# Up projections of a transformer's feed-forward layers by seven block products in place of eight, in rounds of four tiles

## The chip, the cores and the metric

One Trainium2 chip, of which the kernel uses one core. The metric is the time of one execution on the device in microseconds. The engines go by the names of the profile: PE (TensorE) multiplies matrices, DVE (VectorE), ACT (ScalarE) and POOL (GpSimd) work element by element, SP only issues DMA transfers. SBUF is the core's working memory, PSUM the memory into which PE writes.

## What is computed

One step of a two-layer trunk, in float32, for 128 context tokens and 512 latent tokens, which the kernel handles side by side as 640 columns. Each layer is a feed-forward half step, a mixer (attention in layer 0, retention in layer 1) and a second feed-forward half step; so there are four feed-forwards (0 to 3 below). The part that the change touches:

```python
def _modulate(x, mod, s, g):
    h = _rms_norm(x, g)
    return h * (1 + mod[:, :, 3 * s + 1]) + mod[:, :, 3 * s]

def _swiglu(h, w13, w2):
    a, b = jnp.split(h @ w13, 2, axis=-1)
    return (jax.nn.silu(a) * b) @ w2

def _ffn_sublayer(x, mod, s, g, w13, w2):
    return x + 0.5 * mod[:, :, 3 * s + 2] * _swiglu(_modulate(x, mod, s, g), w13, w2)

# mod = silu(cond) @ ada_w[l] + ada_b[l]: nine vectors of 1024 per layer and stream
# D_MODEL = 1024, FFN_DIM = 2816, DEPTH = 2
```

`h @ w13` is the up projection, the product with `w2` the down projection. The 18 modulation vectors need `ada_w`, 2 x 1024 x 9216 numbers, 128 rows or columns of which (512 KB) are called a block below.

## The kernel before

Every large product is made three times over, to keep float32 accuracy: both operands are split into a high part (rounded to the type that PE takes at full speed) and a low part, the rest. PE adds high x high, high x low and low x high. Activations lie transposed: `x` and `h2` hold 8 row tiles (k) of 128 x 640, `h2` with high and low part.

**Weights.** SP loads blocks of 128 x 1024 into a ring of four (`raw`); ACT copies each to its high part, DVE subtracts for the low part (`split` and `split_lo`, L1015), both into the ring `w2`. The counter `wt_lo` tells that a block is ready, `wt_free` that PE is done with it.

**A feed-forward** (`ffn` of each engine) works in rounds of 8, 8 and 6 tiles of 128 rows of the hidden layer. An up tile takes two blocks, one of a, one of b; per tile PE runs 8 k x 2 x 3 x 2 halves of 320 columns = 96 matmuls (`ch_tiles`, L1570; the first tile of a feed-forward by `halves`, L1621, one half of the tokens first, while `h` is still being made). ACT takes SiLU of a out of PSUM (L695), DVE multiplies with b (L1175), ACT copies the high part of g (L697), DVE makes its low part (L1179). Two tiles alternate between two halves of PSUM. After the tiles of a round, eight down tiles (`ch_tile`, L1555) turn the round's g into an addition to x, which DVE makes (`add_to_x`, L1137), m by m.

**Modulation vectors.** The first two are made by PE at the start (L1707), from blocks that the queues of POOL and ACT load; transposes by PE (L1716) turn their rows into columns. The other 16 are made by DVE during feed-forwards 0 to 2: two multiply-and-sum operations per block (`ada_rows`, L1035), placed by the table `ADA_PLAN`; POOL issues the loads into a ring of four.

**The norm** before each sub-layer is made in two halves of the tokens: squares (ACT, POOL), sum (PE), scale (POOL, DVE), broadcast (PE), then eight chunks per half: DVE (L1086), ACT, and the low part by DVE (L1092) or, for odd k, POOL (L508). In the last round the last down tiles are split by halves (`half_tile`, L1632), so that the first half's norm begins while PE works at the second.

Every engine has its own hand-written list; counters are the only tie between them, and an engine that waits for one doesn't look ahead.

## Time and profile before

| | us |
|---|---|
| median of 3 runs | 3154.81 (3152.64 to 3156.49) |
| the profiled execution, its own time | 3154.19 |
| its span in the profile | 3152.5 |
| PE busy | 3064.1 |
| DVE busy | 1483.8 |
| ACT busy | 883.7 |
| POOL busy | 334.2 |

A row of the profile gives the line of the kernel, the engine, the operation, what it writes and reads, how often, the busy time of all together and the mean of one. Matmuls overlap: one of 320 columns is shown with 309 ns, but 8064 of them take 1186.3 us, so the time per matmul is the busy time over the count. On the other engines, too, an operation starts some 0.08 us before the end shown for the one ahead.

### The profile page before, as it was taken

How to read it: one execution, taken by the hardware profiler on the slowest of the kernel's cores; microseconds unless marked ns; L12 is line 12 of the kernel's file. 1: busy time of each engine (PE TensorE's matmuls, PEld its weight loads, DVE VectorE, ACT ScalarE, POOL GpSimd, SP SyncE). 2: the span in 40 equal slices, each digit the busy share in tenths (PEclk: the TensorE clock that was granted, in tenths of full speed). 3: DMA queues.
4: the chain of work that ended last, by engine and by line, in shares of the span. 5: the costliest groups of instructions: out<-in, count | busy, mean ns of one | idle time of the engine just before them, and what ended most of it. 6: DMA issues, size and time to landing. Idle time of an engine off the chain costs nothing.

```text
span 3152.5 us, 47694 instructions
## 1 busy us (share of the span) xinstructions
PE 3064.1 (97%) x19048; PEld 2836.2 (90%) x19048; DVE 1483.8 (47%) x2472; ACT 883.7 (28%) x1354; POOL 334.2 (11%) x453
## 2 busy tenths in 40 slices
PE   8999999989998999999999999999999998999998
PEld 4999999978778999999999998788686976999998
DVE  4665625246757655537642536252533426332323
ACT  3212124244444212123212124222222223222222
POOL 0000002110003000002000002020302004000001
PEclk9999999999999999999999999999999999999999
DMA  6444322211012444323432323112121220222222
GB/s 242 159 161 139 135 73 81 84 53 38 28 54 101 153 142 155 131 80 107 150 131 67 107 80 99 67 61 81 54 74 54 94 67 27 80 74 73 75 73 74
DMA packets 84916, 297.78 MB, mean 94 GB/s; under 512 B 10240, under 2 KB 14624, under 8 KB 83872
## 3 DMA queue, kind: packets, MB, share of 16 engines
q1 hardware_dynamic: 58912, 206.78, 19.3%
q0 software_dynamic: 19680, 72.36, 7.1%
q10 hardware_dynamic: 6176, 16.54, 1.4%
q8 instruction: 108, 1.77, 0.2%
q14 instruction: 40, 0.33, 0.0%
HBM read 288.15 MB, written 7.49 MB: 94 GB/s over the span
## 4 chain that ended last, share of the span: by engine, by line
PE 91%; DVE 5%; ACT 1%; issue 1%; DMA 1%; POOL 1%; SPq 0%; POOLq 0%; ACTq 0%; DVEq 0%
PE ps L1570 38%; PE ps L1555 28%; PE ps L1761 12%; PE ps L1632 2%; PE ps L2033 2%; PE ps L1621 2%; PE ps L2042 2%; PE ps L1818 1%; PE ps L1786 1%; PE ps L2021 1%; PE ps L1801 1%; DMA x<-in_xT 1%; DVE tmp_u L1086 1%; DVE h L1092 1%; POOL tmp_q L475 1%
## 5 line engine op out<-in xcount | busy, mean ns | idle before, releaser
L1570 PE MATMUL ps<-h,w 128*128 128x320 f32 x8064 | 1186.3, 309 | 3.0 <-DVE w L1015 3.0
L1570 PEld LDWEIGHTS ps<-h,w 128*128 128x128 f32 x8064 | 1184.7, 188 | 3.3 <-issue 3.3
L1555 PE MATMUL ps<-g,w 128*128 128x320 f32 x4752 | 702.4, 309 | 2.3 <-DVE g L1524 1.5
L1555 PEld LDWEIGHTS ps<-g,w 128*128 128x128 f32 x4752 | 699.6, 188 | 3.1 <-issue 2.0
L1015 DVE TENSOR_TENSOR w<-raw,w 128x1024 fp32r<-128x1024 f32 x383 | 468.5, 1243 | 286.0 <-ACT w L626 276.0
L1761 PE MATMUL ps<-w,h 128*128 128x512 f32 x1620 | 374.5, 391 | 4.8 <-ACT rv L956 3.1
L626 ACT ACTIVATE w<-raw 128x1024 fp32r<-128x1024 f32 x210 | 219.3, 1060 | 548.1 <-PE ps L1555 446.9
L1761 PEld LDWEIGHTS ps<-w,h 128*128 128x128 f32 x1620 | 302.3, 188 | 70.0 <-issue 6.8
L1175 DVE TENSOR_TENSOR tmp_g<-tmp_s,ps 128x640 f32<-128x640 f32 x88 | 72.3, 821 | 605.4 <-ACT tmp_s L695 605.4
L695 ACT ACTIVATE tmp_s<-ps 128x640 f32<-128x640 f32 x88 | 62.0, 704 | 853.9 <-PE ps L1570 848.5
L1035 DVE CUSTOM_DVE_ANT_0 prod<-ada,crow 128x1024 f32<-128x1024 f32 x256 | 298.4, 1219 | 0.0
L1555 PE MATMUL ps<-h,w 128*128 128x320 f32 (+1 forms) x1440 | 217.3, 311 | 4.2 <-DVE rk L1444 3.1
L1555 PEld LDWEIGHTS ps<-h,w 128*128 128x128 f32 x1440 | 213.0, 188 | 6.7 <-issue 5.1
L633 ACT ACTIVATE w<-raw 128x1024 fp32r<-128x1024 f32 x173 | 173.5, 1045 | 95.2 <-PE ps L1555 95.2
L1137 DVE SCALAR_TENSOR_TENSOR x<-ps,gate,x 128x128 f32<-128x128 f32 (+1 forms) x168 | 84.8, 546 | 235.2 <-PE ps L1555 235.2
L475 POOL TENSOR_TENSOR tmp_q<-tmp_q 128x320 f32<-128x320 f32 (+1 forms) x62 | 79.5, 1283 | 877.5 <-ACT tmp_q L650 875.2
L451 POOL DMA_DIRECT2D ada<-in_ada x132 | 70.0, 531 | 881.2 <-DVE acol L1035 866.9
L1621 PE MATMUL ps<-h,w 128*128 128x320 f32 x576 | 98.2, 322 | 21.4 <-DVE h L1092 21.4
L1179 DVE TENSOR_TENSOR g<-tmp_g,g 128x640 f32 (+1 forms) x88 | 72.6, 825 | 92.1 <-ACT g L697 92.1
L1621 PEld LDWEIGHTS ps<-h,w 128*128 128x128 f32 x576 | 86.6, 191 | 30.7 <-DVE h L1092 24.9
L1632 PE MATMUL ps<-g,w 128*128 128x320 f32 x624 | 96.4, 312 | 0.0
L1632 PEld LDWEIGHTS ps<-g,w 128*128 128x128 f32 x624 | 92.3, 188 | 1.0
(201 smaller groups left out, 1977.1 us busy)
## 6 DMA issues: line engine op xcount, KB each, us to landing
raw<-in_ws SPq DMA_DIRECT2D x383, 512.0 KB, 3.6
ada<-in_ada POOLq DMA_DIRECT2D x132, 512.0 KB, 3.8
ada<-in_ada ACTq DMA_DIRECT2D x6, 1024.0 KB, 16.9
rst<-in_state ACTq DMA_DIRECT2D x4, 1024.0 KB, 4.7
out_new_state<-rsx ACTq DMA_DIRECT2D x8, 512.0 KB, 2.6
x<-in_xT SPq DMA_DIRECT2D x1, 2560.0 KB, 26.0
crow<-in_crow POOLq DMA_DIRECT2D x2, 1024.0 KB, 5.2
rows<-in_rpb POOLq DMA_DIRECT2D x8, 128.0 KB, 2.3
```

The costliest lines, as they stand in the source:

```text
L475: pool.tensor_tensor(acc_sq, acc_sq, new_sq, ALU.add).then_inc(sq_add, 1)
L626: act.activation(w2[:, slot, 0, :], raw[:, slot, :], ACT.Copy).then_inc(wt_hi, 1)
L633: act.activation(w2[:, slot, 0, :], raw[:, slot, :], ACT.Copy).then_inc(wt_hi, 1)
L1015: dve.tensor_tensor(w2[:, slot, 1, :], raw[:, slot, :], w2[:, slot, 0, :].bitcast(fp32), ALU.subtract).then_inc(wt_lo, 1)
L1035: dve.tensor_tensor_reduce(prod[s], ada[:, slot, :], crow[:, s, :], 1.0, 0.0, ALU.mult, ALU.add, acol[:, k, s:s + 1]).then_inc(ada_op, 1)
L1137: ins = dve.scalar_tensor_tensor(part(xn[:, m, :]), part(pair(pr)), g[:, m, st:st + 1], part(xn[:, m, :]), ALU.mult, ALU.add)
L1179: dve.tensor_tensor(g2[:, at, 1, :].rearrange("p o t -> p (o t)"), tmp_g[:, u % 2, :], g2[:, at, 0, :].rearrange("p o t -> p (o t)").bitca ...
L1555: mm = pe.matmul(pair_half(pr, half, width), w2[:, slot, wi, at:at + cols], rhs(k, ri)[:, half * width:(half + 1) * width], start=(k == 0 ...
L1570: mm = pe.matmul(pair_half(pr, half), w2[:, n % RING, wi, k * P:(k + 1) * P], h2[:, k, ri, half * HT:(half + 1) * HT], start=(k == 0 and w ...
L1621: mm = pe.matmul(pair_half(pr, h), w2[:, n % RING, wi, k * P:(k + 1) * P], half_of(h2[:, k, ri, :], h), start=(k == 0 and wi == 0 and ri = ...
L1632: mm = pe.matmul(pair_half(pr, h), w2[:, slot, wi, at:at + P], half_of(rhs(k, ri), h), start=(k == 0 and wi == 0 and ri == 0), stop=(k == ...
L1761: mm = pe.matmul(ps[:, bank_of(t), :], ones_tile(src(k, ri), t), w2[:, n % RING, wi, kk * 512:(kk + 1) * 512], start=(k == 0 and ri == 0 a ...
```

## The change

**Seven products.** In 76 of the 88 up tiles the pair of a and b tiles is taken as a 2 x 2 block matrix: a and b above each other, each cut into its first and last four k. `h` is cut likewise, k by the two halves of the tokens. Strassen's scheme (in Winograd's form) gives the four results by seven products of 4 k x 3 matmuls instead of eight: 84 matmuls. Its left-hand sides are three quarters of the weights as they are and four sums of them (`left_sums`, POOL, into `w2s`); each of the seven gets a high part by ACT (`left_high`) and a low part by DVE (`left_low`) of 128 x 512. Its right-hand sides are three combinations of `h`'s quarters in the new buffer `e2` and one in place of a quarter of `h2` (`t_values`, `quadrant_values`, `t_high`, `t_low`), made once per feed-forward; until they are there, 4, 4, 2 and 2 tiles (`CLASSIC`) are made the old way. The results are put together from PSUM: ACT copies two, DVE makes four additions, POOL one, all on 320 columns; SiLU, product, high and low part of g are made by halves of the tokens.

**Ring of weights.** `w2` is now used as eight half slots. Product m of the next tile takes the half slot that product m-1 of the present tile leaves (`weight_slots`, `wait_slot`).

**Rounds** are (4, 4, 4, 4, 2, 4). g has room for four tiles; down blocks are packed full (22 per feed-forward, not 24). The first two down tiles start without the last k (`first_two`). `MH`, from which tile on the last round goes by halves, is 4 except for the first entry.

**Modulation.** The tables `ADA_UP` and `ADA_DN` put the blocks: mostly one per up tile in feed-forwards 0 to 2, four or five per down phase; the ring has two slots.

**Start.** x is loaded first, in four parts; the scale vector is made before the shift vector, and its transposes, sums and one broadcast go between PE's matmuls for the other; `keep_warm` is gone; odd low parts of the first norm go to POOL.

**Layout.** Buffers of the mixers move into `e2` and `g2`; nothing else changes there.

The diff, cut to its core: the tables, then `left_sums` and the loop of POOL, `seven_products` of DVE, and that of PE.

```diff
-ROUNDS = (8, 8, 6)
+ROUNDS = (4, 4, 4, 4, 2, 4)
+CLASSIC = (4, 4, 2, 2)
-ADA_RING = 4
+ADA_RING = 2
-ADA_PLAN = [[(2, 4), (5, 7), (None, None)], [(8, 10), (11, 13), (None, None)],
-            [(14, 16), (None, 17), (None, None)], [(None, None)] * 3]
+ADA_UP = [[1, 3, 2, 2] + [1] * 18, [1, 3, 2, 2] + [1] * 18, [0, 1] + [1] * 16 + [1, 1] + [1] * 2, [0] * FT]
+ADA_DN = [[4, 5, 5, 5, 1, 2], [4, 4, 4, 4, 0, 0], [4, 4, 4, 4, 1, 0], [0] * 6]
-MH = [5, 5, 4, 5, 5, 4, 5]
+MH = [5, 4, 4, 4, 4, 4, 4]
...
+            def left_sums(q, r, u):
...
+                wait_slot(pool, q, product(q, f, 1))
+                pool.tensor_tensor(s1, quarter(n + 1, 0), quarter(n + 1, 1), ALU.add).then_inc(left_sum, 1)
...
+                pool.tensor_tensor(s2, s1, quarter(n, 0), ALU.subtract).then_inc(left_sum, 1)
...
+                pool.tensor_tensor(s4, quarter(n, 1), s2, ALU.subtract).then_inc(left_sum, 1)
...
+                pool.tensor_tensor(s3, quarter(n + 1, 0), quarter(n, 0), ALU.subtract).then_inc(left_sum, 1)
...
+                        if f >= CLASSIC[q]:
+
+                            pool.wait_ge(v_done, seventh(q, f) + 1)
+                            pool.tensor_tensor(tmp_g[:, f % 2, HT:T], swu[:, f % 2, 0, :], swu[:, f % 2, 1, :], ALU.add
+                                               ).then_inc(c22_done, 1)
...
+            def seven_products(q, r, u):
...
+                before = u and f > CLASSIC[q]
+                if before:
+                    first_half_out(f - 1, n - 2)
+                if not last:
+                    left_low(q, r, u + 1, 0)
+                if before:
+                    first_half_low(f - 1, u - 1)
+                ada_blocks(ADA_UP[q][f])
+                if not last:
+                    left_low(q, r, u + 1, 1)
...
+                dve.tensor_tensor(u2, u2, up1, ALU.add).then_inc(u2_done, 1)
...
+                dve.tensor_tensor(tmp_s[:, s, HT:T], u2, up2, ALU.add).then_inc(c12_done, 1)
...
+                dve.tensor_tensor(v, v, up3, ALU.add).then_inc(v_done, 1)
...
+            def seven_products(q, r, u):
...
+                multiply(0, 0, lambda k, ri: h2[:, k, ri, 0:HT], True)
+                multiply(1, 2, t_of(0), True)
+                multiply(2, 1, t_of(1), True)
+                pe.wait_ge(p_copied, 2 * sg + 2)
+                multiply(3, 2, lambda k, ri: h2[:, 4 + k, ri, HT:T], False)
+                multiply(4, 3, t_of(2), True)
+                pe.wait_ge(p_copied, 2 * sg + 1)
+                multiply(5, 0, lambda k, ri: h2[:, 4 + k, ri, 0:HT], False)
+                pe.wait_ge(v_done, sg + 1)
...
+                multiply(6, 3, lambda k, ri: h2[:, k, ri, HT:T], False)
...
-            keep_warm(17)
```

The seven products are called P0 to P6 below, in the order of the `multiply` lines.

DVE in an up tile of feed-forward 0, before: two splits, product, low part, then modulation (`prod`).

```order
L1015 TENSOR_TENSOR w_52<-raw,w_52 128x1024
L1169 REGISTER_ALU
L1015 TENSOR_TENSOR w_52<-raw,w_52 128x1024
L1173 ISA
L1175 TENSOR_TENSOR tmp_g<-tmp_s,ps 128x640
L1179 ISA
L1179 TENSOR_TENSOR g_84<-tmp_g,g_84 128x640
L1028 ISA
L1035 ISA prod_57,acol<-ada,crow 128x1024
```

DVE in a middle tile now (L1454 is `left_low` of the next tile, L1569, L1577 and L1584 are u2, c12 and v of this one; the other low halves and the eight operations' rest stand before and after):

```order
L1454 TENSOR_TENSOR w_55<-raw,w_55 128x512
L1554 TENSOR_TENSOR g_87<-tmp_g,g_87 128x320
L1317 ISA prod_60,acol<-ada,crow 128x1024
L1317 ISA acol 128x1
L1317 ISA ada,acol<-ada,crow 128x1024
L1317 ISA acol 128x1
L1454 TENSOR_TENSOR w_55<-w2s,w_55 128x512
L1569 TENSOR_TENSOR swu<-swu,ps 128x320
L1454 TENSOR_TENSOR w_55<-w2s,w_55 128x512
L1577 TENSOR_TENSOR tmp_s<-swu,ps 128x320
L1454 TENSOR_TENSOR w_55<-w2s,w_55 128x512
L1584 TENSOR_TENSOR swu<-swu,ps 128x320
```

The additions that PE waits for stand behind the modulation products and between low halves of the next tile.

POOL in an up stretch of feed-forward 0, before: only loads of blocks.

```order
L451 DMA ada<-in_ada 128x1024
L450 REGISTER_ALU
L451 ISA
L451 DMA ada<-in_ada 128x1024
L450 REGISTER_ALU
```

POOL in one middle tile now:

```order
L587 DMA ada<-in_ada 128x1024
L657 TENSOR_TENSOR w2s<-raw 128x512
L661 TENSOR_TENSOR w2s<-w2s,raw 128x512
L664 TENSOR_TENSOR w2s<-raw,w2s 128x512
L666 TENSOR_TENSOR w2s<-raw 128x512
L695 TENSOR_TENSOR tmp_g<-swu 128x320
```

Five operations on two SBUF inputs each have come to POOL, the last of them between DVE's v and the product that DVE makes of its result.

PE at the start, before (L1707 modulation, L1600 sums, L1716 transposes, L1607 broadcast, L1586 warming, L1621 the first up tile):

```order
L1707 MATMUL ps<-ada,sc 2x512 x8
L1707 MATMUL ps<-ada_85,sc 2x512 x24
L1600 MATMUL ps<-ones,tmp_q 80x1 x8
L1716 MATMUL ps<-ident,acc 128x2 x16
L1607 MATMUL ps<-hdiag,ones 128x320 x2
L1586 MATMUL ps<-ident 128x128 x17
L1621 MATMUL ps<-h_50,w_52 128x320 x96
```

And now (L2204, L2028, L2194, L2035 and L2049 are the same in turn):

```order
L2204 MATMUL ps<-ada,sc 2x512 x4
L2204 MATMUL ps<-ada_88,sc 2x512 x18
L2028 MATMUL ps<-ones,tmp_q 80x1 x8
L2204 MATMUL ps<-ada_88,sc 2x512 x2
L2194 MATMUL ps<-ident,acc 128x2 x8
L2204 MATMUL ps<-ada_88,sc 2x512 x6
L2035 MATMUL ps<-hdiag,ones 128x320
L2204 MATMUL ps<-ada_88,sc 2x512 x2
L2035 MATMUL ps<-hdiag,ones 128x320
L2194 MATMUL ps<-ident,acc 128x2 x8
L2049 MATMUL ps<-h_50,w_55 128x320 x96
```

Half of the transposes, the sums and a broadcast stand between the modulation matmuls.

## Rows read from the trace of the kernel before

**Rows 1.** The page: busy shares, and tenths in 40 slices.

```profile
PE 3064.1 (97%) x19048; PEld 2836.2 (90%) x19048; DVE 1483.8 (47%) x2472; ACT 883.7 (28%) x1354; POOL 334.2 (11%) x453
...
PE   8999999989998999999999999999999998999998
...
DVE  4665625246757655537642536252533426332323
```

**Rows 2.** Feed-forwards by window: length, busy PE PEld DVE ACT POOL, clock, DMA.

```profile
73.00:523.00 450.00, 449.04 (x3066) 448.71 (x3064) 248.30 (x363) 101.96 (x120) 35.81 (x53) 1.00 0.38 130
980.00:1440.00 460.00, 456.02 (x3098) 455.16 (x3098) 252.52 (x374) 107.97 (x131) 39.47 (x59) 1.00 0.39 132
1440.00:1900.00 460.00, 456.04 (x3092) 454.39 (x3092) 221.01 (x320) 112.42 (x143) 30.25 (x42) 1.00 0.32 107
2700.00:3140.00 440.00, 439.84 (x3001) 439.35 (x2999) 133.07 (x161) 97.19 (x114) 12.18 (x10) 1.00 0.22 70
```

**Rows 3.** Groups by line and shape: count | busy us, mean ns | idle before.

```profile
L1570 PE MATMUL ps<-h,w 128*128 128x320 f32 x8064 | 1186.3, 309 | 3.0 <-DVE w L1015 3.0
...
L1035 DVE CUSTOM_DVE_ANT_0 prod<-ada,crow 128x1024 f32<-128x1024 f32 x256 | 298.4, 1219 | 0.0
L626 ACT ACTIVATE w<-raw 128x1024 fp32r<-128x1024 f32 x210 | 219.3, 1060 | 548.1 <-PE ps L1555 446.9 <-PE ps L1761 96.7 <-PE ps L1621 2.5
...
L1175 DVE TENSOR_TENSOR tmp_g<-tmp_s,ps 128x640 f32<-128x640 f32 x88 | 72.3, 821 | 605.4 <-ACT tmp_s L695 605.4
...
L1137 DVE SCALAR_TENSOR_TENSOR x<-ps,gate,x 128x512 f32<-128x512 f32 x84 | 62.3, 742 | 0.0
...
L1137 DVE SCALAR_TENSOR_TENSOR x<-ps,gate,x 128x128 f32<-128x128 f32 x84 | 29.5, 351 | 235.2 <-PE ps L1555 235.2
...
L650 ACT ACTIVATE tmp_q<-x 128x320 f32<-128x320 f32 x46 | 21.2, 469 | 63.6 <-DVE x L1115 54.0 <-POOL tmp_q L475 8.2 <-DVE tmp_q L1257 0.7
L1035 DVE DVE_READ_ACCUMULATOR2_ANT acol<- 128x1 f32 x256 | 21.0, 82 | 0.0
```

**Rows 4.** Single lines, inputs in SBUF: ns min/median/max of one.

```profile
L1015 DVE TENSOR_TENSOR w<-raw,w x383: 1210/1219/1850, 41.3 to 3123.7; 128x1024 fp32r<-128x1024 f32 x192
...
L1482 DVE TENSOR_TENSOR rg<-rg x20: 677/682/1733, 2053.8 to 2629.8; 128x512 f32<-128x512 f32 x20
...
L508 POOL TENSOR_TENSOR h<-tmp_u,h x40: 847/880/1271, 526.1 to 2685.5; 128x320 fp32r<-128x320 f32 x40
...
L607 POOL TENSOR_TENSOR rg<-rg,ron x36: 1260/1267/1302, 2043.1 to 2626.8; 128x512 f32<-128x512 f32 x36
```

**Rows 5.** DVE and POOL in order of time: start us, length us.

```profile
538.41 1.83 DVE L1015 TENSOR_TENSOR w<-raw,w 128x1024 fp32r<-128x1024 f32 x1
540.16 0.54 DVE L1086 SCALAR_TENSOR_TENSOR tmp_u<-x,amul,ps 128x320 f32<-128x320 f32 x1
...
538.28 0.88 POOL L508 TENSOR_TENSOR h<-tmp_u,h 128x320 fp32r<-128x320 f32 x1 [2.88 <-ACT h L670]
539.70 1.26 POOL L508 TENSOR_TENSOR h<-tmp_u,h 128x320 fp32r<-128x320 f32 x1 [0.54 <-ACT h L670]
...
2267.91 1.29 DVE L1482 TENSOR_TENSOR rg<-rg 128x512 f32<-128x512 f32 x2
```

**Rows 6.** The start, in order of time: start us, length us.

```profile
18.40 22.48 PE L1707 MATMUL ps<-ada,sc 128*2 128x512 f32 x52 [1.12 <-DMA ada<-in_ada]
...
41.15 1.90 ACT L736 ACTIVATE acc<-ps 2x1024 f32<-2x1024 f32 x2
...
42.20 6.05 PE L1716 MATMUL ps<-ident,acc 2*128 2x2 f32 x32
...
58.73 14.32 PE L1621 MATMUL ps<-h,w 128*128 128x320 f32 x96
```

**Rows 7.** DMA issues: count, size of one, us from issue to landing.

```profile
x<-in_xT SPq DMA_DIRECT2D x1, 2560.0 KB, 26.0
```

**Rows 8.** What ended PE's idle time before L1621: us in all, times.

```profile
  DVE h L1092: 46.3, 42
```

More of the change, by code:

```diff
@@ L305, in build @@
         rpos = over("rpos", 8, end)
+        rsx = over("rsx", 2 * DV, end)
         rtmp = rope_tmp
@@ L673, in norm_tail @@
                             norm_sq(KD - 1, nn, ready, 1)
+                        if not nn and h and k == 0:
+                            split(2, 2)
                     if nn and l is None and h == 0:
@@ L1038, in ada_out @@
[L1038 to L1051 removed]
+                    slot = slot_of(n)
```

919 lines of the change are left out of this document (648 added, 271 removed).

## The prediction, made before the changed kernel ran

> **What bounds the kernel now.** First the page's busy shares: PE 3064.1 of 3152.5 us, DVE 1483.8, POOL 334.2 [rows 1]. Then the four feed-forward stretches by window: in each PE is busy for 99 to 100% of the time, at a granted clock of 1.00, while DVE is busy 248.3 of 450 us in the first, 252.5 and 221.0 of 460 in the next two, and 133.1 of 440 in the last; POOL is under 9% everywhere [rows 2]. So nothing but matmuls sets the time there, and whatever removes matmuls pays in full as long as no other engine becomes late. Third, the price list by line [rows 3] and, for what two engines do to each other, the spread of durations of two-input operations [rows 4] and a stretch of DVE and POOL side by side [rows 5]. Last the first 73 us, where PE waits [rows 6, 7], and who keeps the first tiles waiting later on [rows 8].
>
> **What is removed.** An up tile of 96 matmuls costs 96 x 0.147 = 14.1 us (1186.3 us for 8064 [rows 3]); by seven products it is 84, 12.35 us. 12 of the 88 tiles stay as they are (4, 4, 2, 2), 76 change: 76 x 12 x 0.147 = **134 us off** PE. Down projections keep their number of matmuls, the weights their traffic.
>
> **What DVE does for it.** Per changed tile: seven low halves of 128x512 (0.61 us from start to start, 1.29 for two [rows 5]), eight operations on 320 columns, and in feed-forwards 0 to 2 one block of modulation weights. A 320-column operation takes about 0.41 us: 0.82 for 640 columns less 0.33 us for 320 of them [rows 3]. A block is two products and two reads, (298.4 + 21.0) us / 128 = 2.5 us [rows 3]. Sum: 4.3 + 3.3 + 2.5 = 10.1 us, 7.6 without a block, where before it was 2 x 1.15 + 2 x 0.75 = 3.8 and the block. Alone that fits into 12.35. ACT makes seven high halves (half of 1.06 us and a little) and six operations of 320 columns (0.47) [rows 3]: some 7 us, never late in total.
>
> **What POOL does, and the term that decides.** POOL gets four sums of 128x512 per tile (1.27 us each by its product of that size) and one of 128x320 (0.88) [rows 4]. It did no arithmetic in an up stretch before. The side-by-side stretch shows that this isn't free for DVE: its 1024-column split started at 538.41, while POOL's operation ran from 538.28 to 539.16, and took 1.83 us, not 1.22: it ended 1.08 after POOL's. POOL's next, started at 539.70, took 1.26 instead of 0.88: it ended 0.72 after DVE's. DVE's operation with one input in PSUM, started beside it at 540.16, took its usual 0.54 [rows 5]. So an operation of DVE with both inputs in SBUF and one of POOL go one after the other, each holding the other off for its length less 0.13 us; extremes of 1.85 and 1.27 us are in the spread of both lines [rows 4]. Holds: DVE 0.55 (512 columns), 0.35 (320), 1.1 (1024); POOL 1.15 and 0.75.
> The Trainium skill has this as a rule (SBUF, "Who interferes with whom"): a DVE instruction with two SBUF inputs contends with a GpSimd instruction that reads SBUF, under an exclusive lock. By that rule the modulation product, with both inputs in SBUF, is held off as well. On the splits the trace agrees (1.83 for 1.22 us); on the modulation product no run here shows it.
>
> Now one middle tile of a round in feed-forwards 0 to 2, from the end of DVE's addition v (the last product P6 may start) to the next v. Of DVE's fifteen operations eleven and both modulation products have all inputs in SBUF; only four read PSUM. POOL's sums for tile f+1 can't start earlier than their weight slot, which is free when a product of tile f ends: at 3.6, 5.4, 7.1 and 8.9 us. Walk: low 4 to 0.68; POOL's sum for the second half to 1.43; low 5 to 1.98; product with SiLU to 2.4; ACT's copy to 2.9; low of g to 3.4; low 6 to 4.2; POOL's s1 to 5.3, beside DVE's addition from PSUM, but the multiplication behind it waits, to 5.66; s2 to 6.8; low 0 to 7.4; s4 to 8.5; low of g to 8.9; first modulation product to 10.0; s3 to 11.15; second to 12.2; low 1, u2, low 2, c12, low 3, v: 15.3. PE would be done at 12.4. Bounds: 10.1 + 0.6 (waits for ACT and for itself) + 5.35 (every hold on top) = 16.0 above; below, 12.8, the sum of all holds. I take **15.0**, near the walk, since some of its ties will fall the other way: 2.6 us of PE idle per middle tile, more than the 1.75 that the tile saves.
> - Middle tiles: two in each of four full rounds, in three feed-forwards: 24 x 2.6 = **+62**.
> - First tile of rounds 1 to 5 (15 tiles): DVE comes out of the down phase late. Per down tile it has 0.93 us for x (two operations of 0.35 and 0.74 [rows 3], overlapped) and 2.5 for a block, against 24 x 0.147 = 3.5 on PE; from the first down tile's end, 6.2 us into the phase, it has 4 x 2.5 + 8 x 0.93 + 7 x 0.61 + 4 holds of 1.15 = 26.3 to do and ends at 32.5, PE at 28.2: 4.3 late. Then the same contention: s4 done at 6.6, first modulation product 7.6, s3 8.8, second 9.9, then low 1 to v: 13.0 instead of 10.6. 15 x 2.3 = **+34**.
> - Last tile: no sums for a next one, so one hold of 0.75 is left and DVE needs 10.1 + 0.6 + 0.75 = 11.4 us: nothing.
> - Feed-forward 3 has no blocks. The same walk gives 12.8: 14 tiles x 0.4 = **+6**.
> - The four combined right-hand sides, once per feed-forward: nine DVE operations of 1280 columns, twice 0.82 less the fixed part = 1.45 us each, 13 us, and three of POOL (1280/512 x 1.27 = 3.2 us each). Where four tiles stay (0, 1) they land before the first down block's split: DVE reaches it some 4 us after PE; then x and the first tile lag, 8 us each. Where two stay, ACT's copies and v of the first changed tile are late: 7 us with blocks (2), 4 without (3). **+27**, between 10 and 45.
> - Six rounds for three: 24 more x additions per feed-forward hide under PE (0.93 of 3.5 us). After the two-tile round only 12 matmuls (1.8 us) cover the chain out, multiply, copy, low of 2.5 to 3 us: 4 x 1 = **+4**. Five blocks per down phase in feed-forward 0: m=5's x is late by 0.7, the tile behind by 0.7 more: **+4**.
> - Norms behind a feed-forward: the half round that covers the first half's chain is 7.1 us of PE, not 7.9. PE already waits 46.3 us for h over all of them [rows 8]; I add **+3** (0 to 6).
> - Start: PE begins the first tile at 58.7, though its modulation products end at 40.9 [rows 6]. 6.05 us of transposes, the scale and the shift lie between, and 17 warming matmuls. Now the scale's transposes (3 us) and the statistics lie inside the products, so that behind them come a copy of the row (half of 1.90), the shift's 3 us of transposes and one chunk's copy and low half (1.4): 41 + 5.4 = 46 to 47. Chunks arrive every 1.1 us, so the tile ends near 66 instead of 73.05. x (26.0 us to land [rows 7]) now goes first and delays the blocks: −10 to +3, I take **−7**.
> Sum: −134 + 62 + 34 + 6 + 27 + 4 + 4 + 3 − 7 = −1. The profiled execution took 3154.19 us, as good as the median of 3154.81: **3154 us**.
>
> **The rivals.** (1) The holds cost half. For: a modulation product, a custom operation, never met POOL in this trace and may not be held off; then s3 falls beside it. Middle tile 13.8, first tile 12: 24 x 1.2 + 15 x 1 less: 3110 us. Against: its inputs are two SBUF tiles, like those of the split.
> (2) PE stays the bound: POOL's sums fall into DVE's pauses. Then 62, 34 and 6 vanish: 3052. Against: the sum of holds alone, 12.8, is above 12.35, and DVE has no pauses with a block to do.
> (3) Slower: POOL and DVE on one path. Each hold comes on top (16.0), the lag of a first tile adds 1 us, the right-hand sides cost 45: +24 +15 +18: 3211. It decides from 15.0 upwards, the tile length at which the sum is zero. For: DVE takes its operations in order, and each wait delays all behind it.
> That the products aren't fewer is excluded: the instruction order counts 84 per tile.
>
> **How the numbers follow.** Forecast 3154 (3125 to 3185) 0.47; (1) 0.22; (2) 0.10; (3) 0.21. Half of (2) and the far end of (3) left out: **3075 to 3205**. 0.2% is 6.3 us, about what a measurement can tell from no change. Of the forecast's 0.47, 0.14 are faster, 0.17 the same, 0.16 slower. Faster 0.14 + 0.22 + 0.10 = 0.46; same 0.17; slower 0.37.
>
> **What would show it.** PE's matmul groups shorter by 134 us of busy time, but PE idle some 130 us more, with DVE's v and low halves as releasers, in feed-forwards 0 to 2 and hardly in 3. DVE's 512-column lows well above 0.68 us in the mean, POOL's sums above 1.27. The time between P6 of two middle tiles: 15.0 (0 to 2), 12.8 (3). If lows stay at 0.68 us, or feed-forwards 0 to 2 gain as much as 3, the deciding term is wrong. If the modulation product's mean stays 1.22 us, rival (1) holds.

## The result, and the profile of the changed kernel

| | before | changed |
|---|---|---|
| median of the runs, us | 3153.76 (3152.64 to 3156.49) | 3235.78 (3234.15 to 3237.37) |
| profiled execution, span us | 3152.5 | 3235.3 |
| ratio to before | | 1.0261, 95% interval 1.0247 to 1.0275 |

The changed kernel is 2.6% slower, 82 us, and lies above the range of the prediction. Its page, to be held against [rows 1]:

```profile
PE 3001.2 (93%) x18102; PEld 2743.4 (85%) x18102; DVE 2234.2 (69%) x3520; ACT 1132.9 (35%) x2058; POOL 983.4 (30%) x856
...
PE   7999988998998899988899998999999999799998
...
DVE  4899988335756999987998987443352524877766
```

TensorE did lose matmuls, 946 of 19048 (76 x 12 by the seven products, 34 with `keep_warm`), but its busy time fell by 63 us only and it stands idle for 234 us instead of 88. In the first three feed-forwards VectorE is mostly at 8 or 9 tenths where it was mostly at 5 to 7. A full round of four tiles by windows, in the first, the third and the fourth feed-forward (length, busy PE PEld DVE ACT POOL, clock, DMA), for [rows 2]:

```profile
153.20:214.30 61.10, 53.63 (x337) 52.61 (x338) 56.84 (x78) 25.83 (x50) 27.94 (x22) 0.94 0.36 121
...
1712.00:1771.00 59.00, 54.11 (x353) 53.06 (x352) 51.49 (x77) 21.26 (x40) 18.52 (x17) 0.97 0.40 134
2836.00:2887.00 51.00, 50.93 (x346) 50.54 (x346) 33.72 (x51) 15.84 (x31) 18.28 (x13) 1.00 0.20 63
```

In the first two VectorE is busy for 87 to 93% of the time and TensorE waits; in the last TensorE is busy throughout. The only work that the fourth lacks is the modulation products. The groups by line (count | busy us, mean ns | idle before), for [rows 3] and [rows 4]:

```profile
L2090 PE MATMUL ps<-h,w 128*128 128x320 f32 x3648 | 616.2, 325 | 112.1 <-DVE swu L1584 86.1
...
L1454 DVE TENSOR_TENSOR w<-w2s,w 128x512 fp32r<-128x512 f32 x304 | 260.5, 863 | 24.5 <-POOL w2s L661 12.7 <-POOL w2s L664 8.7
L1317 DVE CUSTOM_DVE_ANT_0 prod<-ada,crow 128x1024 f32<-128x1024 f32 x128 | 204.3, 1596 | 4.4 <-DMA ada<-in_ada 3.5
L1317 DVE CUSTOM_DVE_ANT_0 ada<-ada,crow 128x1024 f32<-128x1024 f32 x128 | 203.6, 1591 | 4.4
```

The seven products (L2090) wait for v (L1584, the addition that the last product of a tile needs) for 86 us. A low half takes 0.86 us in the mean where its median is 0.68, a modulation product 1.59 where it took 1.22. One middle tile shows why. VectorE, from one v to the next (start us, length us):

```profile
272.04 0.47 DVE L1584 TENSOR_TENSOR swu<-swu,ps 128x320 f32<-128x320 f32 x1
...
273.18 1.37 DVE L1449 TENSOR_TENSOR w<-raw,w 128x512 fp32r<-128x512 f32 x1
...
277.13 1.08 DVE L1548 TENSOR_TENSOR tmp_g<-tmp_s,tmp_g 128x320 f32<-128x320 f32 x1
...
278.75 1.56 DVE L1554 TENSOR_TENSOR g<-tmp_g,g 128x320 fp32r<-128x320 f32 x1
280.23 2.31 DVE L1317 CUSTOM_DVE_ANT_0 prod<-ada,crow 128x1024 f32<-128x1024 f32 x1
...
282.59 2.19 DVE L1317 CUSTOM_DVE_ANT_0 ada<-ada,crow 128x1024 f32<-128x1024 f32 x1
...
287.51 0.48 DVE L1584 TENSOR_TENSOR swu<-swu,ps 128x320 f32<-128x320 f32 x1
```

And GpSimd beside it:

```profile
276.51 1.36 POOL L657 TENSOR_TENSOR w2s<-raw 128x512 f32<-128x512 f32 x1 [1.99 <-PE ps L2090]
278.24 1.72 POOL L661 TENSOR_TENSOR w2s<-w2s,raw 128x512 f32<-128x512 f32 x1 [0.38 <-PE ps L2090]
...
282.06 1.63 POOL L666 TENSOR_TENSOR w2s<-raw 128x512 f32<-128x512 f32 x1 [0.60 <-PE ps L2090]
```

An operation of VectorE with both inputs in SBUF that meets one of GpSimd's is longer by 0.6 to 1.1 us: 1.56 and 1.08 instead of 0.49, 2.31 and 2.19 instead of 1.22, 1.37 instead of 0.69. In all 4.4 us in this tile, which is 15.5 us long where 84 matmuls need 12.35. Of the 4.4 the four weight sums make 3.7; the 1.37 meets GpSimd's addition of v's half.

Where the 82 us lie, from the starts of the stages on TensorE in the profiled executions (us; a feed-forward after the first is counted from its second tile, and what lies ahead of it goes to the stretch before; e2, e5 and e15 are runs told of below: without most of GpSimd's sums, with eight products in every tile, and the best version):

| stretch | before | e5 | changed | e2 | e15 |
|---|---|---|---|---|---|
| up to the first tile | 58.7 | 54.9 | 55.7 | 55.9 | 56.8 |
| feed-forward 0 | 488.0 | 506.1 | 526.9 | 473.0 | 499.8 |
| first mixer | 437.9 | 436.0 | 440.2 | 442.3 | 438.8 |
| feed-forward 1 | 477.0 | 481.9 | 502.6 | 457.9 | 473.9 |
| feed-forward 2 | 473.9 | 478.3 | 504.5 | 451.6 | 478.2 |
| retention | 752.4 | 751.5 | 754.4 | 753.7 | 753.5 |
| feed-forward 3 | 464.6 | 468.1 | 451.0 | 438.0 | 437.7 |

### The profile page after: what moved, and what is told of

It is laid out like the page before. It is cut to its first block, busy times and chain, and to the rows that moved or that the text cites. A ratio compares the mean times of both kernels' runs of the same rounds, so it can differ in the third digit from the quotient of the medians.

```text
span 3235.3 us, 47601 instructions
## 1 busy us (share of the span) xinstructions
PE 3001.2 (93%) x18102; PEld 2743.4 (85%) x18102; DVE 2234.2 (69%) x3520; ACT 1132.9 (35%) x2058; POOL 983.4 (30%) x856
## 4 chain that ended last, share of the span: by engine, by line
PE 61%; DVE 22%; issue 9%; ACT 4%; POOL 3%; DMA 1%; DVEq 0%; POOLq 0%; ACTq 0%
PE ps L2090 14%; PE ps L2124 13%; PE ps L2256 11%; PE ps L1988 10%; DVE w L1454 3%; DVE prod L1317 3%; PE ps L2528 2%; POOL tmp_q L610 2%; PE ps L2537 2%; DVE w L1449 1%; DVE x L1423 1%; PE ps L2313 1%; PE ps L2281 1%; DVE ada L1317 1%; PE ps L2049 1%
## 5 line engine op out<-in xcount | busy, mean ns | idle before, releaser
L2090 PE MATMUL ps<-h,w 128*128 128x320 f32 x3648 | 616.2, 325 | 112.1 <-DVE swu L1584 86.1
L2090 PEld LDWEIGHTS ps<-h,w 128*128 128x128 f32 x3648 | 575.7, 199 | 136.1 <-DVE swu L1584 97.2
L2090 PE MATMUL ps<-e,w 128*128 128x320 f32 x2736 | 426.0, 309 | 0.0
L2090 PEld LDWEIGHTS ps<-e,w 128*128 128x128 f32 x2736 | 407.7, 188 | 0.0
L1303 DVE TENSOR_TENSOR w<-raw,w 128x1024 fp32r<-128x1024 f32 x135 | 181.0, 1349 | 275.2 <-ACT w L820 274.5
L833 ACT ACTIVATE w<-w2s 128x512 fp32r<-128x512 f32 x304 | 189.6, 627 | 424.5 <-POOL w2s L657 201.6
L1454 DVE TENSOR_TENSOR w<-w2s,w 128x512 fp32r<-128x512 f32 x304 | 260.5, 863 | 24.5 <-POOL w2s L661 12.7
L1423 DVE SCALAR_TENSOR_TENSOR x<-ps,gate,x 128x128 f32<-128x128 f32 x352 | 175.5, 544 | 111.2 <-PE ps L2124 106.9
L820 ACT ACTIVATE w<-raw 128x1024 fp32r<-128x1024 f32 x135 | 140.6, 1059 | 229.9 <-PE ps L1988 128.2
L1988 PEld LDWEIGHTS ps<-h,w 128*128 128x128 f32 x1440 | 213.0, 188 | 5.4 <-issue 5.1
L1317 DVE CUSTOM_DVE_ANT_0 ada<-ada,crow 128x1024 f32<-128x1024 f32 x128 | 203.6, 1591 | 4.4
```

The costliest lines, as they stand in the source:

```text
L820: act.activation(w2[:, slot_of(n), 0, :], raw[:, slot, :], ACT.Copy).then_inc(wt_hi, 1)
L833: act.activation(left(q, f, m, 0), left_value(q, f, m), ACT.Copy).then_inc(left_hi, 1)
L1303: dve.tensor_tensor(w2[:, slot, 1, :], raw[:, n % RING, :], w2[:, slot, 0, :].bitcast(fp32), ALU.subtract).then_inc(wt_lo, 1)
L1317: dve.tensor_tensor_reduce(slot if s else prod0, slot, crow[:, s, :], 1.0, 0.0, ALU.mult, ALU.add, acol[:, k, s:s + 1]).then_inc(ada_op, 1)
L1423: ins = dve.scalar_tensor_tensor(part(xn[:, m, :]), part(pair(pr)), g[:, m, st:st + 1], part(xn[:, m, :]), ALU.mult, ALU.add)
L1454: dve.tensor_tensor(lo, left_value(q, f, m) if m else quarter(n, 0), hi, ALU.subtract).then_inc(left_lo, 1)
```

## The experiments

The theories. **A**: VectorE's list sets the tile in the first three feed-forwards, and what makes it too long is that GpSimd's sums hold it off. **B**: TensorE's lower clock after its idles costs something of its own; the prediction had no term for it. Rivals are named with each run. "v to v" is the time from one addition v of VectorE to the next, that is, the length of a tile. The first two take one party of the contention away.

**e1: without most of the modulation product.** Line 1317:

```diff
-dve.tensor_tensor_reduce(slot if s else prod0, slot, crow[:, s, :], 1.0, 0.0,
+dve.tensor_tensor_reduce((slot if s else prod0)[:, 0:8], slot[:, 0:8], crow[:, s, 0:8], 1.0, 0.0,
```

> The changed kernel with the modulation products of the feed-forwards' tiles (VectorE, line 1317) computed over 8 columns of 1024; the rest of each modulation vector is left out, all their transfers and waits stay. Theory A (the three tiles of a round in the first three feed-forwards are set by VectorE's sum, 15.3 us from v to v, because this product is in it and GpSimd's sums hold it at 1.59 us where it takes 1.22 alone): these feed-forwards then go like the fourth, v to v 12.8 us, full rounds 50.7 to 51 us instead of 58 to 61, and with 12 such rounds, the two-tile rounds and the down projections the time is 3100 to 3135 us. Theory B (the clock: TensorE at its lower level after idles of about 3.7 us adds some 50 us by itself): the lower level goes from 164 us to near the 50 us of the kernel before, which is part of the same gain. Rival C (the order of the work and the latency from PSUM to v set the tile, not VectorE's load): v to v stays at 14.5 us or more and the time at 3195 or more.

Measured: 3096.44 us (ratio to before 0.9817, 0.9801 to 0.9834), 4 us below A's range. v to v 12.9 in the middle tiles, rounds as in the fourth feed-forward; TensorE's time at the lower clock 72 instead of 164 us. Rival C is out. But a shorter list alone would do this too; it doesn't show the holds.

**e2: without most of GpSimd's weight sums.**

```diff
-s1, s2, s4, s3 = (left_value(q, f, m) for m in range(1, 5))
+s1, s2, s4, s3 = (left_value(q, f, m)[:, 0:8] for m in range(1, 5))
...
-dve.tensor_tensor(lo, left_value(q, f, m) if m else quarter(n, 0), hi, ALU.subtract)
+dve.tensor_tensor(lo, quarter(n, 0), hi, ALU.subtract)
```

(Not shown: GpSimd's other inputs are cut to 8 columns too, and ScalarE's high halves read the plain weights as well.)

> The changed kernel with GpSimd's four weight sums of each seven-product tile computed over 8 columns of 512, and their splits reading the plain weights instead (so the left sides of products 2 to 5 are left out), all waits and orders kept. It takes GpSimd's large reads away from beside VectorE and leaves VectorE's list as it is. Theory A with holds (VectorE's splits of 0.86 us in the mean and modulation products of 1.59 us fall to 0.68 and 1.22 us): per tile some 7 x 0.1 to 0.18 + 0.37, so 1.1 to 1.6 us off the 15.3 us from v to v, and with some 36 middle tiles and 12 last ones 3165 to 3190 us. Rival D (no hold between the two engines; the means are long for another reason): mean of the splits stays over 0.8 and the time is within 10 us of 3236.

Measured: 3070.87 us (0.9732, 0.9716 to 0.9748), 107 us below the middle of my expectation: v to v is 12.3 us in every tile, which is TensorE's own 84 matmuls. I had multiplied means (0.86 for 0.68), and a mean over all low halves hides that the holds of one tile add up to 4.4 us. VectorE keeps its whole list here, modulation products too. Its splits and products (ns min/median/max):

```profile
L1459 DVE TENSOR_TENSOR w<-raw,w x380: 675/685/720, 141.1 to 3014.2; 128x512 fp32r<-128x512 f32 x190
...
L1322 DVE CUSTOM_DVE_ANT_0 ada<-ada,crow x128: 1224/1225/2461, 81.0 to 1820.0; 128x1024 f32<-128x1024 f32 x128
```

The same lines of the changed kernel, for the maxima:

```profile
L1454 DVE TENSOR_TENSOR w<-w2s,w x304: 674/684/1804, 151.4 to 3177.9; 128x512 fp32r<-128x512 f32 x152
...
L1317 DVE CUSTOM_DVE_ANT_0 prod<-ada,crow x128: 1210/1219/3984, 76.8 to 1965.8; 128x1024 f32<-128x1024 f32 x128
```

Of the low halves that stood beside the sums (L1459) none is longer than 0.72 us any more, 1.80 before; those right behind v (L1454) still take up to 1.37, beside the one addition that GpSimd kept. Its two longest products (3.98 us) stand beside right-hand sums, which it kept too. This run is the changed kernel with TensorE as the bound, so the difference to it, taken over the times from v to v, says where the 163 us went: 24 middle tiles in feed-forwards 0 to 2 73.5; 16 last tiles 6.6; 10 passages from a full round to the next first tile 36.7; 3 passages over the two-tile round's down projection 17.7; the whole of feed-forward 3 6.5; from one feed-forward's last v to the next one's first 17.2; ahead of the first v 4.7.

**e4: another order of VectorE's list.**

```diff
-ada_blocks(ADA_UP[q][f])
 if not last:
     left_low(q, r, u + 1, 1)
...
 dve.tensor_tensor(v, v, up3, ALU.add).then_inc(v_done, 1)
+ada_blocks(ADA_UP[q][f])
```

> The changed kernel with each modulation product on VectorE moved from ahead of the tile's last gating multiply to just behind v; same work, another order. Theory A (the sum of VectorE's work sets the tile): v to v stays at 15.3 us and the time is 3225 to 3250 us. Rival C (latency: what stands between the arrival of the products and v sets the tile): v comes 1.2 to 1.6 us earlier in each of some 48 tiles and the time is 3160 to 3180 us.

Measured: 3255.07 us (1.032, 1.0303 to 1.0337), 5 us above what A gave. v to v is now 17 to 18, 14.7 to 16.2 and 13.8 to 14.0 within a round: some 46 to 47 us for three instead of 43.7. The product no longer delays its own tile's v but the next one's. The latency ahead of v isn't the cause; the sum is.

**e7: the sums on VectorE.** The run that decides between holds and lateness: if GpSimd's sums hurt because they came late, VectorE with four more operations must be worse; if they hurt by holding, better.

```diff
-if u + 1 < nf and f + 1 >= CLASSIC[q]:      # GpSimd
+if u + 1 < nf and f + 1 == CLASSIC[q]:
     left_sums(q, r, u + 1)
...
+dve.tensor_tensor(left_value(q, f, m), a, b, op).then_inc(left_sum, 1)   # ahead of low 1, 1, 2 and 3
```

> The changed kernel with the weight sums of the tiles after the first of each round taken from GpSimd and given to VectorE, between its other operations (4 more operations of 0.6 to 0.68 us in its list per tile); nothing is left out. Theory A with holds (VectorE's own work is 11.3 us per middle tile where GpSimd's sums are gone, and the holds cost it 4 us, more than the sums would cost on it): v to v falls from 15.3 to 13.5 to 14.2 us in the first three feed-forwards and stays at or under 12.8 in the fourth, and the time is 3140 to 3190 us, faster although VectorE has more to do. Rival H (the shortening of GpSimd's sums helped because they came too late for TensorE or ScalarE, VectorE's list being full by itself): four more operations lengthen the tile to 17 us or more, and the time is over 3290.

Measured: 3163.28 us (1.0035, 1.0021 to 1.005): 72 us faster than the changed kernel with more work on the engine that is the bound. v to v 14.0 in the first three feed-forwards, 12.3 in the fourth. VectorE there:

```profile
258.97 0.69 DVE L1473 TENSOR_TENSOR w2s<-w2s,raw 128x512 f32<-128x512 f32 x1
259.57 1.22 DVE L1317 CUSTOM_DVE_ANT_0 prod<-ada,crow 128x1024 f32<-128x1024 f32 x1
...
266.98 1.38 DVE L1449 TENSOR_TENSOR w<-raw,w 128x512 fp32r<-128x512 f32 x1
```

A sum costs 0.69 us on VectorE, less 0.08 of overlap, 2.4 for the four. On GpSimd it takes 1.36 to 1.72 and costs VectorE 0.6 to 1.1 in waiting, 3.7 for the four. The one operation that is still held (1.38) meets the one sum that stayed on GpSimd, of v's half. Theory A stands, rival H falls.

**e3, e8, e14: the clock.** TensorE in the changed kernel's round from 242.7 on (start us, length us, instruction group, [idle before]):

```profile
251.59 1.92 PE L2090 MATMUL ps<-h,w 128*128 128x320 f32 x12
257.19 5.24 PE L2090 MATMUL ps<-h,w 128*128 128x320 f32 x24 [3.68 <-DVE swu L1584]
262.27 3.68 PE L2090 MATMUL ps<-e,w 128*128 128x320 f32 x24
```

After 3.68 us of idle the next 24 matmuls take 5.24 us, and the 24 behind them 3.68: the granted clock is at its lower level of 1.2 GHz for 3.4 us, then at 2.4 again. 597 matmuls of 320 columns are spaced so, 66 us more than at full clock; in the kernel before it was 117 and 12 us. Time at the lower level: 164 us, 50 before (in each some 2 us of it behind the last instruction). Whether that costs the same in the end was tried by giving TensorE small matmuls ahead of the wait:

```diff
+if fill:
+    pe.wait_ge(up_free, FT * q + f + 2)
+    for _ in range(fill):
+        pe.matmul(ps[:, 4 * (1 - s) + 3, 0:P], ident, ident, start=True, stop=True, skip_group_check=True)
 pe.wait_ge(v_done, sg + 1)
```

With 20 of them:

> The changed kernel with 20 small matmuls (128x128 by 128 columns, into a PSUM bank that is free) put on TensorE ahead of its wait for v in the tiles of the first three feed-forwards that aren't the last of a round; nothing of the result is left out. Theory B (the clock falls because TensorE stands idle some 3.7 us for v in the second tile of a round, and the next 24 or so matmuls are then spaced at twice their time): the time at the lower level falls from 164 us to under 90, rounds of 58 to 61 us lose 1 to 1.5 us each where TensorE is late after the wait, and the time is 3195 to 3225 us, v to v staying at 15.3. Rival E (the lower clock costs nothing, because VectorE sets the round anyway and TensorE only waits less for v): the granted clock rises and the time stays at 3230 to 3240.

With 14, or 28 where the wait is 3.7 us:

> The changed kernel with small matmuls on TensorE ahead of its wait for v, as in the run with 20, but fewer than the wait is long: 14 (1.6 us) in the tiles of the first three feed-forwards that aren't the last of a round, 28 (3.3 us) where the wait is 3.7 us. Theory B (the clock is a cost of its own): time at the lower level falls from 164 us to under 90, and the time to 3185 to 3220 us. Rival E (where the clock falls VectorE sets the tile, so a slower TensorE only waits less): v to v stays at 15.3, the level's time falls as much, and the time stays within 8 us of 3236.

Measured: 3281.45 us (1.04, 1.0383 to 1.0417) and 3247.74 us (1.0303, 1.0285 to 1.032). The lower level fell to 86 us in both, as B says, and both were slower, as neither says. The traces tell why: one such matmul is two records 112 ns apart, so 20 took 4.6 us, 14 took 3.3 and 28 took 6.4, longer than the waits that they were to fill. I had counted 112 ns for one. Hence once more with half as many:

> The changed kernel with 7 small matmuls (1.6 us by the trace of the run with 14) ahead of TensorE's wait for v in the tiles of the first three feed-forwards that aren't the last of a round, 14 (3.1 us) where the wait was 3.7 us; shorter than each wait. Theory B (the clock is a cost of its own): time at the lower level falls from 164 us to 100 or less and the time to 3190 to 3222 us. Rival E (VectorE sets these tiles, TensorE at full clock only waits longer): the level's time falls as much, v to v stays at 15.3, and the time is 3228 to 3240.

Measured: 3221.83 us (1.0219, 1.0203 to 1.0234), 14 us less than the changed kernel, lower level 83 us. Middle tiles are as long as before, 15.3 us (the 24 together 0.1 us shorter): there E is right, VectorE sets them. The gain is in 16 last tiles, 12.0 to 12.2 for 12.0 to 13.0 and once 14.1 (10.2 us), in the passages between rounds (1.6 us in all), and ahead of the next feed-forwards' first v (4.8). So the clock costs at least 14 of the 163 us, in those tiles that TensorE itself sets. It isn't all of the clock: 373 matmuls are still spaced wide, 39 us more than at full clock. So 28 of the 54 us were taken away and half of that came back as time; the other half had stood inside waits for VectorE. What stayed, some 26 us more than before, was not tried.

**e5: eight products throughout, with everything else of the change.**

```diff
-CLASSIC = (4, 4, 2, 2)
+CLASSIC = (FT, FT, FT, FT)
```

(the loops over tiles by eight products now run in all rounds.)

> The changed kernel with no tile by seven products: all 88 tiles of the up projections by eight block products as in the kernel before, while the rounds of four tiles (4, 4, 4, 4, 2, 4), the new layout in SBUF and the new start stay. Theory A (all that was lost was lost in the seven-product tiles): the time is that of the kernel before less 3 us at the start, plus some us for twice as many rounds of accumulation: 3145 to 3170 us. Rival G (rounds of four, layout or start carry a good part of the 82 us): 3185 us or more.

Measured: 3176.29 us (1.0071, 1.0054 to 1.0087), 23 us slower than before. That lies between the two theories' numbers: rounds of four, layout and start cost 23 of the 82 us, the seven products the other 59. The table puts 18 of it into feed-forward 0. There VectorE has its modulation products and twice as many updates of x: TensorE waits 1.2 to 1.6 us ahead of four rounds (at 143, 229, 315 and 401 us; low halves of line 1315 end 7.0 us of its waits there), and the down projection of the two-tile round takes 16.1 us where its matmuls need 14.1. The first tile takes 17.0 instead of 14.3 us: without `keep_warm` its first 6 us are at the lower clock (a stretch of 6.8 us from 54.0 on; in the kernel before such a stretch had ended at 57.0, ahead of the tile's start at 58.7). The other three pay 3.5 to 4.9 us each.

**e6: seven products in the fourth feed-forward alone**, `CLASSIC = (FT, FT, FT, 2)`.

> The kernel of the run before, with the seven products in the fourth feed-forward alone (its tiles 3 to 22), the only one without modulation products on VectorE. Theory A: that feed-forward took 481.3 us in the kernel before and 470.3 in the changed one, so this is 8 to 14 us faster than the kernel with eight products throughout: 3135 to 3160 us, and with the start's 3 us it is faster than the kernel before by 0.2 to 0.5%. Rival: with the rounds themselves dear, it stays above 3170.

Measured: 3162.14 us (1.0028, 1.0019 to 1.0038), 14 us less than with eight products throughout, as A said, but from a base that is 18 us above the middle of what I had expected of e5: just outside my range, and still slower than before.

**e9, e10, e11: kept apart.** If the two don't bear each other, modulation products can stand in tiles by eight products, which leave VectorE room, and seven products where there are none:

```diff
-CLASSIC = (4, 4, 2, 2)
+CLASSIC = (12, 12, 10, 2)
...
-ADA_UP = [[1, 3, 2, 2] + [1] * 18, [1, 3, 2, 2] + [1] * 18, [0, 1] + [1] * 16 + [1, 1] + [1] * 2, [0] * FT]
+ADA_UP = [[1, 3, 2, 2, 3, 3, 3, 3, 3, 3] + [0] * 12, [1, 3, 2, 2, 3, 3, 3, 3, 3, 3] + [0] * 12, [0, 1, 3, 3, 3, 3, 3, 3] + [0] * 14, [0] * FT]
```

(The loops are those of e5, the sums on VectorE those of e7; in feed-forward 2 the first two down projections carry five blocks in place of four.)

> A version built on theory A: modulation products and seven products are kept apart. In the first three feed-forwards the first 12, 12 and 10 tiles go by eight products and carry the modulation products (three to a tile, none in the last two of these, where the sums of the right-hand side are made), the other tiles go by seven products without any; the fourth has seven products from tile 3; the weight sums inside a round are on VectorE as in the run before last. All is computed. Theory A: the tiles by seven products take 12.3 us from v to v (52 tiles of 1.76 us less than by eight products is 92 us off the 3176 of the kernel with eight products throughout), less 13 us in the fourth and some us in each of the others for the right-hand sums: 3095 to 3130 us. Rival J (three modulation products to a tile make VectorE or their transfers late in the tiles by eight products, 14.1 us each): 3140 or more.

With fewer tiles by eight products:

> As the run before, with the first 10, 10 and 8 tiles by eight products and more of the modulation products in the down projections (up to 6 in one of 28.3 us). Theory A: 6 tiles more by seven products, 10 us less, of which the fuller down projections take some back: 3085 to 3130 us. Rival J: six modulation products with eight updates of x make the down projection longer than 28.3 us, and it is slower than the run before by 5 us or more.

With the sums back on GpSimd:

> As the run before last (12, 12 and 10 tiles), with the weight sums on GpSimd as in the changed kernel. Theory A: with no modulation product in the tiles by seven products the holds leave VectorE 12.8 us from v to v there, as in the fourth feed-forward of the changed kernel: 0.5 us in each of some 25 middle tiles and 1 us at each round, 10 to 25 us more than with the sums on VectorE. Rival: GpSimd's sums cost nothing where VectorE has room; the two are within 5 us.

Measured: 3158.05 us (1.0017, 1.0007 to 1.0026), 3202.06 (1.0156, 1.0139 to 1.0173) and 3168.46 (1.0052, 1.0035 to 1.0069). The first two are slower than A's ranges, by 28 and 72 us. The tiles by seven products do what A says (49.4 to 51.4 us for a full round, 50.7 to 52.1 with the sums on GpSimd, which costs 10 us in all). The loss came from elsewhere, rival J. TensorE's waits in the first of the three:

```profile
PE ps L2047 <- DVE w L1315: 37.3, 17, 5.6
```

37 us for the low halves of tiles by eight products. With three blocks in a tile VectorE has 7.9 us of modulation products in one piece, and the third block, in a ring of two, makes it wait another 1.5 us. It comes late into the down projection and has five more blocks there: TensorE ends one at 235.9, VectorE's last update of x for it at 242.2. Rounds are 57.5 to 60.1 us long, not 56.5, and TensorE waits 5.5 to 5.6 us behind three of the down projections. With more blocks in the down projections (e10) even rounds of seven products become longer, 57.3 us in feed-forward 0.

**e12, e13: where the right-hand sums stand.** The first tile by seven products waits for sums of 128x1280. In feed-forward 2 of the changed kernel, VectorE and GpSimd:

```profile
1521.32 3.95 DVE L1303 TENSOR_TENSOR w<-raw,w 128x1024 fp32r<-128x1024 f32 x1 [1.09 <-ACT w L820]
1525.19 4.22 DVE L1462 TENSOR_TENSOR e2s<-h 128x1280 f32<-128x1280 f32 x1
1529.52 4.05 DVE L1465 TENSOR_TENSOR e2s<-e2s 128x1280 f32<-128x1280 f32 x1
...
1521.25 2.94 POOL L673 TENSOR_TENSOR e2s<-h 128x1280 f32<-128x1280 f32 x1
1524.13 3.94 POOL L676 TENSOR_TENSOR e2s<-h 128x1280 f32<-128x1280 f32 x1
1528.03 4.19 POOL L680 TENSOR_TENSOR tscr<-h 128x1280 f32<-128x1280 f32 x1
...
1525.41 15.84 PE L2003 MATMUL ps<-h,w 128*128 128x320 f32 x96 [2.46 <-DVE w L1303]
1547.85 3.28 PE L2090 MATMUL ps<-h,w 128*128 128x320 f32 x12 [6.59 <-DVE w L1454]
```

A split of 1.22 us takes 3.95 and sums of 1.49 take 4.22 and 4.05, each beside a GpSimd operation of 2.9 to 4.2 us. TensorE waits 2.46 us for that split, ahead of the second tile, then 6.59 us ahead of the first seven-product tile, and again behind it. To see if the place or the work costs:

```diff
-CLASSIC = (12, 12, 10, 2)
+CLASSIC = (12, 12, FT, 4)
```

(against e9; the tables `ADA_UP` and `ADA_DN` change too, as the text below says, with 5, 5, 5, 5, 2, 3 blocks in the down projections of feed-forward 0.)

> As the run with 12, 12 and 10 tiles by eight products and the sums on VectorE, but: the third feed-forward goes wholly by eight products with its modulation products as in the changed kernel, the fourth has four tiles by eight products instead of two, and the last tiles of a round carry fewer modulation products (1 instead of 3). All is computed. If the right-hand sums cost by their place, the fourth feed-forward loses two tiles of 1.76 us and gains the 10 to 11 us that TensorE lost around its first tile by seven products: 6 to 8 us less than the 445 us it took. The third is some 5 us shorter than in that run, the first two 3 to 8 us together: 3135 to 3148 us, faster than the kernel before by 0.1 to 0.6%. If it is the work itself, wherever it stands, the fourth feed-forward becomes 3 us longer and the time is 3148 to 3158.

> As the run before, with seven products in tiles 11 to 22 of the third feed-forward too, and its modulation products in the tiles and down projections ahead of them (5 in each down projection of 28 us). Theory A with the place right: 12 tiles by 1.76 us less the delay that the fuller down projections bring, 5.5 us at each of two: 3 to 12 us less than the run before. Rival: VectorE's list in the down projections is full, and it is as slow or slower.

Measured: 3143.77 us (0.997, 0.9959 to 0.9982) and 3149.3 (0.9983, 0.9974 to 0.9992). In the first of them, feed-forward 3:

```profile
2733.91 1.49 DVE L1496 TENSOR_TENSOR e2s<-e2s 128x1280 f32<-128x1280 f32 x1
2735.51 1.49 DVE L1499 TENSOR_TENSOR e2s<-e2s 128x1280 f32<-128x1280 f32 x1
2737.03 1.49 DVE L1501 TENSOR_TENSOR e2s<-e2s 128x1280 f32<-128x1280 f32 x1
```

GpSimd had done its three by 2719, more than a tile earlier; none of VectorE's sums is held, and TensorE goes from the second tile to the end of the first down projection in 70.6 us, what e5 took there. The feed-forward, counted from its second tile, is 435.8 us long, 445.5 in the run with two tiles by eight products. The place was the price, from the second tile on. What the place did not mend is the wait ahead of the second tile: GpSimd's first sum still starts as soon as h is there, the split beside it takes 3.94 us for 1.22, and TensorE waits 2.45 us. Such a wait stands in every feed-forward with seven products in every run here, e15 too (in e6 in feed-forward 3 alone, in e5 in none). More seven-product tiles in feed-forward 2 (e13) bring nothing that can be measured: what they save, the fuller down projections and the right-hand sums take back (a round of 63.0 instead of 56.5 us, a first pair of seven-product tiles in 29.6 instead of 24.8).

**e15: the best version.** As e12, with the modulation products of feed-forward 0 taken out of its short and its last down projection:

```diff
-# feed-forward 0: tiles 1, 3, 2, 2, 3, 3, 2, 1, 3, 3; down projections 5, 5, 5, 5, 2, 3
-# feed-forward 1: tiles 1, 3, 2, 2, 3, 3, 2, 1, 3, 3; down projections 5, 5, 4, 4, 0, 1
+# feed-forward 0: tiles 1, 3, 2, 2, 3, 3, 3, 2, 3, 3, 1, 0; down projections 4, 5, 5, 5, 1, 2
+# feed-forward 1: tiles 1, 3, 2, 2, 3, 3, 3, 1, 3, 3; down projections 5, 5, 4, 4, 0, 0
```

> As the run with 12, 12, 22 and 4 tiles by eight products and the sums on VectorE, with the modulation products of the first feed-forward moved out of its last two down projections (3 and 1 less there and 1 less in the first) into its tiles 7 to 12. If they cost by standing in a down projection that is short or whose x the norm waits for, these two phases lose 3 to 8 us and the time is 3135 to 3142 us; if VectorE's list is full anyway, the tiles become longer by as much and it stays at 3143 to 3150.

Measured: 3138.89 us, ratio to before 0.9951 (0.9937 to 0.9964): 0.5% faster than the kernel before and 97 us faster than the changed one. Its page:

```profile
PE 3007.3 (96%) x18558; PEld 2771.5 (88%) x18558; DVE 1894.6 (60%) x3201; ACT 1017.9 (32%) x1712; POOL 482.4 (15%) x555
```

and what it still waits for most:

```profile
PE ps L2093 <- DVE h L1390: 25.6, 26, 1.9
PE ps L2047 <- DVE w L1315: 23.2, 14, 3.7
```

## Why the prediction was wrong

The mechanism of the prediction was right, the sum wasn't. By its steps:

- **134 us off TensorE: right.** With the holds of the weight sums gone (e2) a tile is 12.3 us, and the time is 105 us below that of eight products throughout; what e2 keeps, the right-hand sums and the waits ahead of the second tiles, costs it 34 and 8 us by the counts below, more than the 29 between. TensorE's busy time, which was to fall by as much, fell by 63: matmuls at the lower clock alone put 54 us more into it than before.
- **The holds, and the modulation product among them: right.** Rival (1) rested on the product not being held off. It is: 2.31 us in the tile above. The Trainium skill's rule (SBUF — State Buffer, "Who interferes with whom") speaks of a VectorE instruction with two SBUF inputs beside a GpSimd instruction that reads SBUF; the trace agrees for this custom operation too (1.22 alone, 2.19 to 2.31 beside GpSimd). The size was right as well: 1.15 us foreseen for a sum of 512 columns, 1.07 measured (1.56 for 0.49).
- **Middle tiles: the walk was right to 0.1 us** (15.3 in its own tally, 15.3 to 15.8 measured, 15.4 in the mean, and 12.8 for 12.8 in the fourth feed-forward). Then I took 15.0 because "some of its ties will fall the other way". None did. 73.5 us where the sum has 62: 11 missed, at the very place from which the sign of the result was said to hang. The lower bound of 12.8, called "the sum of all holds", doesn't follow from the working either: the holds add up to 5.35 there.
- **Passages between rounds**: 13 in the first three feed-forwards, 54.4 us together, where the sum has 34 and 4. Ten of them lose 3.7 us each instead of 2.3; the three over the two-tile round lose 5.9. There I had looked at TensorE's cover for the chain out, and not at VectorE, which has seven low halves and its updates of x to do in a down projection of 14 us.
- **Last tiles: "nothing"** became 6.6 us. It is the clock: with small matmuls ahead of the waits (e14) these tiles are 12.0 to 12.2 us long.
- **Right-hand sums: the step that failed most clearly.** "Nine DVE operations of 1280 columns ... 1.45 us each" took the price of an operation alone, a page after holds had been worked out for all others. From the second tile of the feed-forward (in feed-forward 0 from the first) to the end of its first down projection the changed kernel takes longer than e5 would with 1.76 us off each tile by seven products, by 8.8 us in feed-forward 0, 7.5 in 1, 18.7 in 2 and 12.8 in 3: 48 us against 27. It lies beyond the range of 10 to 45 that I gave for it. In e2 the same count gives 8.7, 7.8, 10.3 and 7.0, so in feed-forwards 2 and 3 some 14 us went with GpSimd's weight sums. In feed-forward 3 e12 shows that all 12.8 went with the place. The wait ahead of the second tile of feed-forwards 1 to 3, 2.6 us each more than in e5, comes on top and has no term.
- **Rounds, layout, norms, start: +4 in the sum, 23 measured (e5).** I had priced each edge as if VectorE were idle behind it. Feed-forward 0 alone lost 18. Part of it is the start: −7 in the sum; in e5 the first tile starts 3.8 us earlier but takes 2.7 longer, at the lower clock, for want of the warming matmuls.
- **The clock: no term.** The prediction lets TensorE stand idle 40 times for 2 to 4 us and prices a matmul at 147 ns behind each. 14 us at least (e14).
- Feed-forward 3: +6 forecast, 6.5 measured.

The misses are 11 + 16 + 7 + 21 + 19 + 14 = 88 us for the 82 measured; some of it stands in two entries (the clock in the last tiles and behind the right-hand sums, the short down projection in e5 too). Counted from e5, −134 and what the terms measured, 73.5 + 6.6 + 54.4 + 6.5 + 48 + 8 (the waits ahead of the second tiles), make 63, where the changed kernel took 59 us more than e5; some of these were taken against e2 and some against e5, so this checks no more than that nothing large is missing. Rival (3) had the right sign, and its condition, a tile of 15.0 us or more, was met; its size (3211) lacked the same terms. What the prediction said would show it was mostly seen: low halves above 0.68 us, GpSimd's sums above 1.27 (1.54 to 1.76), v as the releaser.

The first mixer's stretch is 436 to 442 us long in kernels that don't differ there because it reaches to the second tile of feed-forward 1. The first tile takes 20.5 us, or 22.1 with 3.4 us of it at the lower clock, and the wait behind it is nothing (e5) or 2.6 to 3.2 us; without the two the stretch is 414.0 to 415.5 us, and 417.5 in e2, whose last 2 us are open. Not settled: how much of e5's 23 us is the rounds, the layout, and the new tables and ring of the modulation blocks; no run has one without the others.

## To carry to other kernels

Work given to an idle GpSimd isn't free for a VectorE that has become nearly full: where both read SBUF with two inputs, most of GpSimd's time comes on top of VectorE's list (4.4 us for five operations in the tile above, which take 0.88 to 1.27 us each when nothing meets them), and the same work on VectorE itself can be cheaper (here 2.4 us a tile instead of 3.7 of holds, 72 us in all). When an engine that set the time gets less to do, walk the other engine's list at every edge of the loops too, not only in the middle tile, and don't round a walk down where the sign hangs on it. And a mean per operation doesn't give what a contention costs; the longest ones, added up over one tile, do.
